# Hybrid block kernel: scaling of the second group's input, the layer norm's mean and x's second load, each at another place

## Chip, cores and metric

One core of a Trainium2 chip runs the whole program. The metric is the device time of one execution in microseconds (us), the median of several. One profiled execution stands beside it, with a record of each instruction on TensorE (PE), VectorE (DVE), ScalarE (ACT), GpSimd (POOL) and of each transfer. SyncE (SP) only issues transfers.

## What is computed

For 512 tokens of width 2048, all in float32:

```
a = rmsnorm(x, norm_mix_g);  z = a @ w_in      # conv GLU input | q | k | v | gate logits of two branches
y_attn = banded_sink_attention(q, k, v, sinks) @ w_attn_out
y_conv = silu(layernorm(causal depthwise conv, 31 taps, of GLU)) @ w_conv_out
h = x + (sigmoid(g_conv) * y_conv + sigmoid(g_attn) * y_attn) @ w_out
xn = rmsnorm(h, norm_ffn_g)
s  = scores of (xn @ peer_w_q) against 128 keys, 8 heads x 2 halves -> top 16 x top 16 -> 16 experts a head
h  = h + sum over 128 experts of gelu(u_tab[e] . xn) * gate * v_tab[e]
out = rmsnorm(h, final_norm_g)
```

## The kernel before

**Two groups.** The tokens are four blocks of 128. Group 1 (`g1`, n = 0) is block 0, 128 columns wide; group 2 (`g2`, n = 1) is blocks 1 to 3, 384 columns wide. TensorE does the dense part of `g1`, then that of `g2`. The dense part is 106 units; a unit is 16 matmuls of the program (32 in the trace) with one weight tile of 1 MB, which SP loads into one of four slots of `raw` as soon as the unit four before has freed it. The units run: keys, values and queries; GLU with the attention between its units; branch 0 of the mix (attention, `U_A` = 26); branch 1 (convolution, `U_B` = 50); the product with `w_out` (`U_OUT` = 74); the expert queries (`U_PQ` = 90).

**The mix.** `MIX_ORDER` walks gate 0, gate 1, branch 0, gate 2, branch 1, and so on to gate 7, branch 6, branch 7: a gate is two units from `aT`, a branch one unit from `OT` (attention) or `uT` (convolution). ScalarE takes a gate's sigmoid, and VectorE multiplies in `products` and so frees banks 2 and 3 of PSUM for the next branch unit.

**Layer norm of the convolution.** VectorE adds up eight tiles (`layer_norm(g, 0)`, L916), TensorE spreads the mean with one matmul (`ln_mean`, L422, bank 2), ScalarE copies it out, VectorE subtracts it (part 1, L920), ScalarE squares, TensorE sums the squares (`ln_var`, L429), ScalarE takes the root, VectorE multiplies (part 2, L930), ScalarE applies Silu. Branch unit 0 of branch 1 waits for Silu.

**Input of group 2.** `input_T(g2)` stands behind branch unit 3 of `g1`'s branch 1. ScalarE squares the three rows of x (L1072), VectorE scales them (L599), TensorE transposes them (L309), ScalarE and VectorE copy them out. Their loads stand on SP's queue behind units `U_B` + 2, + 4 and + 6.

**Expert rows.** Each of 128 experts of a block costs a gathered row of `u_tab` (VectorE L690) and one of `v_tab` (L701), 1 MB each over 128 partitions, which POOL gathers into a ring of seven slots. Block 0's 256 rows are laid into `g2`'s dense part; blocks 1 to 3 follow it, once `g2`'s queries have given their experts.

**The order on VectorE** is fixed when the program is built. `until(t)` puts taps of the convolution (`step_taps`, L855) and expert rows (`step_rows`) one by one ahead of the next dense step for as long as a modelled clock is below that step's due time. Four of five turns try a tap first. In `g1` there are only taps. `choose` (L637 to L663) picks the experts of one head.

**x again.** `g2.h` lies over `g2.aT`. The three blocks of x are loaded into it once the last gate has read `aT`: one transfer of 3 MB on SP's queue between the loads of `w_out` (L1324), for which VectorE waits before the first addition of `w_out`'s result (L1014).

Of the kernel before, what the change touches and what calls it, by code (L numbers as in the profile page):

```python
# [15 lines left out]
P = 128  # L16
TB = 4
# [20 lines left out]
NW = 4  # L38
# [112 lines left out]
def build(nc, x, norm_mix_g, w_in, conv_dw_w, conv_dw_b, conv_ln_g, conv_ln_b, w_conv_out, attn_sinks,  # L151
          w_attn_out, w_out, norm_ffn_g, peer_w_q, peer_sub_keys, peer_u, peer_v, final_norm_g, out):
    ctx = ExitStack()
    with ctx:
# [89 lines left out]
        def of_block(m):  # L244
# [8 lines left out]
        consts_loaded, g2b_loaded, gfin_loaded, sk_loaded, x_reloaded = (  # L253
            sem(n) for n in ("consts_loaded", "g2b_loaded", "gfin_loaded", "sk_loaded", "x_reloaded"))
# [35 lines left out]
        def _(pe):  # L290
# [141 lines left out]
            def mix(g, branch):  # L432
                i = (U_A, U_B)[branch]
                for what, it in MIX_ORDER:
                    tag = (what, g.n, branch, it)
                    if what == "gate":
                        for u in range(2):
                            unit(g, i, 0, tag, [g.aT[:, u * UK + k, :] for k in range(UK)], u == 0, u == 1)
                            i += 1
                            if branch and (it, u) == (0, 0):  # L440
                                ln_mean(g)
                            if branch and (it, u) == (1, 0):
                                ln_var(g)
                    else:
                        if branch:
                            pe.wait_ge(silu_done, CC * (g.n + 1))
                        acts = [g.uT[:, k, 0:g.t] if branch else g.OT[:, k, :] for k in range(UK)]
                        unit(g, i, 2, tag, acts, True, True)
                        i += 1
                        if branch and g.n == 0 and it == 3:  # L450
                            input_T(g2)
# [99 lines left out]
        def _(v):  # L551
# [41 lines left out]
            def input_T(g):  # L593
                v.wait_ge(x_squared, g.blocks[-1] + 1)
                root_mean(g, 0, g.n + 1)
                v.wait_ge(inv_done, g.n + 1)
                for m in range(g.nb):
                    at = g.stat(9)[0] + m
                    v.tensor_scalar(g.xs[:, m, :], (H0[:, :] if g.n == 0 else g.xs[:, m, :]), stat[:, at:at + 1], None, ALU.mult)\  # L599
                     .then_inc(scaled, 1)  # L600
                if g.n == 0:
                    v.wait_ge(free[4], 1)
                evacuate_T(g, "xT", g.aT, g1T)
# [193 lines left out]
            clock = 0.0  # L797
# [149 lines left out]
            def dense(g):  # L947
# [33 lines left out]
                for branch in range(2):  # L981
                    u = (U_A, U_B)[branch]
                    if branch:
                        while taps is not None:
                            step_taps()
                        layer_norm(g, 0)
                        clock += 7 * fast
                    for what, it in MIX_ORDER:
                        here = ("mix", branch, what, it)
                        u += 2 if what == "gate" else 1  # L990
                        if branch and (what, it) == ("gate", 0):
                            until(u * us - 0.6 * us)
                            layer_norm(g, 1)
                            dense_op(0, 8 * fast)
                        elif branch and (what, it) == ("gate", 1):
                            until(u * us - 0.6 * us)
                            layer_norm(g, 2)
                            dense_op(u * us - 0.6 * us, 8 * fast + g.t / 150)
                        elif what == "branch":
# [3 lines left out]
                            if branch and g.n == 0 and it == 3:  # L1003
                                input_T(g2)
                if g.n:
                    v.wait_ge(x_reloaded, 16)
                for og in range(D // UC):
                    here = ("out", og)
                    for m in range(g.nb):
                        t = us * (U_OUT + 2 * og + 1 + (m + 1) / g.nb)  # L1010
                        until(t)
                        h = g.h[:, m, og * UC:(og + 1) * UC]
# [37 lines left out]

            input_T(g1)
# [18 lines left out]
        def _(act):  # L1070
# [14 lines left out]
            def input_T(g):  # L1085
# [6 lines left out]
                root(g, 0, g.n + 1)  # L1092
# [44 lines left out]
            def layer_norm(g, part):  # L1137
# [5 lines left out]
                if part == 2:  # L1143
# [6 lines left out]
                    act.activation(g.rstd, g.rstd, ACT.Sqrt).then_inc(lnstd_done, 1)  # L1150
                    for c in range(CC):
# [4 lines left out]
            def dense(g):  # L1156
# [35 lines left out]
                for branch in range(2):  # L1192
                    for what, it in MIX_ORDER:
                        if what == "gate":
                            if branch and it < 2:
                                layer_norm(g, it + 1)
# [51 lines left out]

            input_T(g1)
# [35 lines left out]
        def _(sp):  # L1285
# [26 lines left out]
            for n in range(2 * UNITS):  # L1312
# [5 lines left out]
                if n in (U_B + 2, U_B + 4, U_B + 6):  # L1318
                    m = (n - U_B) // 2
# [3 lines left out]
                if i == U_OUT - 2 + NW:  # L1323
                    sp.dma_start(g2.h[:, :, :], xt[:, 1:, :]).then_inc(x_reloaded, 16)  # L1324
# [35 lines left out]
```

## Time and profile before

| | |
|---|---|
| median of 3 runs | 3669.88 us (3669.75 to 3671.27) |
| the profiled execution | 3671.65 us, its span 3669.9 us |
| busy of the span | PE 59%, DVE 77%, ACT 7%, POOL 26% |
| HBM read | 1308.8 MB, of which gathers 1073.8 MB; mean 358 GB/s |

Group 1's dense part runs to about 458 us, group 2's to about 1727 us, and blocks 1 to 3 of the experts run from there to the end. Read the chain of work that ended last for what bounds a stage; a busy share is a mean over stages of different kinds.

### The profile page before, as it was taken

The numbers are of one execution on the slowest core, as the hardware profiler recorded it, in microseconds if no ns is written. First come the engines' busy times: TensorE is split into PE (matmuls) and PEld (weight loads), VectorE is DVE, ScalarE is ACT, GpSimd is POOL, SyncE is SP. The second block draws the span as 40 slices with busy tenths as digits, with TensorE's granted clock in tenths as the row PEclk, the third lists the DMA queues.
The fourth block names the chain that finished last, engine by engine and source line by source line (L and its number), as shares of the span: only waits on it lengthen the run. The fifth ranks groups of instructions, "written<-read, shape, count | busy, mean of one in ns | idle before, by whom it ended". The sixth has DMA issues, their size and how long they took to land.

```text
span 3669.9 us, 23325 instructions
## 1 busy us (share of the span) xinstructions
PE 2170.4 (59%) x8363; PEld 1372.9 (37%) x8363; DVE 2809.8 (77%) x3528; ACT 266.3 (7%) x597; POOL 972.2 (26%) x1032
## 2 busy tenths in 40 slices
PE   8989988999999688899000265500026550003565
PEld 8988855655555357765000022200012220001221
DVE  2711394678987858766999988899998889998776
ACT  2120101320020000010000000000000000000000
POOL 0000031011222323200333333333333334333332
PEclk9999999999999898999555577755557775556777
DMA  8887896558889999952799999999999999999998
GB/s 284 270 297 241 277 393 257 173 206 294 301 311 407 417 360 416 398 210 69 323 428 427 427 427 428 427 411 427 427 418 427 427 427 416 427 427 428 427 427 342
DMA packets 371602, 1314.54 MB, mean 358 GB/s; under 512 B 20208, under 2 KB 237600, under 8 KB 238624
## 3 DMA queue, kind: packets, MB, share of 16 engines
q0 software_dynamic: 147456, 1073.81, 70.3%
q1 hardware_dynamic: 224032, 239.25, 19.8%
q8 instruction: 66, 1.08, 0.1%
q14 instruction: 48, 0.39, 0.0%
HBM read 1308.79 MB, written 4.19 MB: 358 GB/s over the span
## 4 chain that ended last, share of the span: by engine, by line
PE 45%; DMA 36%; DVE 14%; issue 2%; POOL 1%; ACT 1%; another core or an unknown queue 1%; DVEq 0%; POOLq 0%; SPq 0%; ACTq 0%
PE PS L326 33%; DMA ring<-in_peer_u,idx 17%; DMA ring<-in_peer_v,idx 14%; DVE ring L690 8%; PE PS L543 6%; PE PS L465 4%; DVE PS L701 3%; DMA raw<-in_w_out 2%; DMA raw<-in_w_in 1%; POOL ring L1281 1%; DMA B<-in_x 1%; PE PS L309 1%; DMA raw<-in_peer_w_q 0%; PE PS L368 0%
## 5 line engine op out<-in xcount | busy, mean ns | idle before, releaser
L543 PE MATMUL PS<-ring,O 128*128 128x512 f32 x768 | 557.7, 893 | 1359.8 <-DMA ring<-in_peer_v,idx 1359.8
L690 DVE SCALAR_TENSOR_TENSOR ring<-ring,PS 128x2048 f32<-128x2048 f32 x512 | 1160.5, 2285 | 52.1 <-DMA ring<-in_peer_u,idx 32.7
L701 DVE SCALAR_TENSOR_TENSOR PS<-ring,hact,PS 128x2048 f32<-128x2048 f32 x412 | 970.2, 2355 | 200.6 <-DMA ring<-in_peer_v,idx 144.0
L1281 POOL DMA_INDIRECT ring<-in_peer_u,idx x512 | 491.8, 960 | 1746.1 <-DVE ring L690 1210.5
L543 PEld LDWEIGHTS PS<-ring,O 128*128 128x128 f32 x768 | 213.5, 292 | 1703.3 <-DMA ring<-in_peer_v,idx 1442.2
L1281 POOL DMA_INDIRECT ring<-in_peer_v,idx x512 | 479.4, 936 | 922.0 <-DVE PS L701 427.2
L326 PE MATMUL PS<-B,raw 128*128 128x384 f32 x1856 | 621.3, 494 | 38.1 <-DMA raw<-in_w_in 37.0
L326 PEld LDWEIGHTS PS<-B,raw 128*128 128x128 f32 x1856 | 353.9, 193 | 287.5 <-DMA raw<-in_w_in 39.7
L326 PE MATMUL PS<-ring,raw 128*128 128x128 f32 x2880 | 335.3, 279 | 11.6 <-DMA raw<-in_peer_w_q 5.2
L326 PEld LDWEIGHTS PS<-ring,raw 128*128 128x128 f32 x2880 | 331.5, 196 | 14.1 <-DMA raw<-in_peer_w_q 5.3
L465 PE MATMUL PS<-raw,A 128*128 128x256 f32 x768 | 179.4, 398 | 31.7 <-DMA raw<-in_w_out 20.1
L465 PEld LDWEIGHTS PS<-raw,A 128*128 128x128 f32 x768 | 154.0, 201 | 57.3 <-DMA raw<-in_w_out 21.8
L326 PE MATMUL PS<-A,raw 128*128 128x384 f32 x512 | 166.5, 486 | 1.1 <-ACT U L1214 1.1
L855 DVE SCALAR_TENSOR_TENSOR M<-U,vecs,M 128x384 f32<-128x384 f32 x232 | 128.2, 613 | 1.5 <-DVE U L905 0.3
L326 PEld LDWEIGHTS PS<-A,raw 128*128 128x128 f32 x512 | 96.7, 190 | 67.1 <-issue 1.4
L326 PE MATMUL PS<-U,raw 128*128 128x384 f32 x256 | 88.2, 503 | 18.0 <-issue 17.5
L1239 ACT ACTIVATE O<-ident,hact 128x128 f32<-128x128 f32 x96 | 37.5, 400 | 799.0 <-PE PS L543 797.9
L938 DVE TENSOR_TENSOR ring<-PS,ring 128x128 f32<-128x128 f32 x32 | 9.0, 290 | 109.3 <-PE PS L326 109.3
L326 PE MATMUL PS<-O,raw 128*128 128x384 f32 x256 | 83.7, 486 | 0.0
L875 DVE SCALAR_TENSOR_TENSOR A<-negdist,PS 128x256 f32<-128x256 f32 x48 | 17.0, 417 | 85.3 <-PE PS L368 85.3
L326 PEld LDWEIGHTS PS<-U,raw 128*128 128x128 f32 x256 | 50.0, 197 | 55.3 <-issue 23.8
L1105 ACT ACTIVATE hact<-hid 128x128 f32<-128x128 f32 x4 | 1.2, 309 | 902.8 <-DVE gates L679 902.8
(217 smaller groups left out, 1190.3 us busy)
## 6 DMA issues: line engine op xcount, KB each, us to landing
raw<-in_w_in SPq DMA_DIRECT2D x116, 1024.0 KB, 6.3
raw<-in_w_out SPq DMA_DIRECT2D x32, 1024.0 KB, 7.9
raw<-in_peer_w_q SPq DMA_DIRECT2D x32, 1024.0 KB, 5.5
raw<-in_w_attn_out SPq DMA_DIRECT2D x16, 1024.0 KB, 6.3
raw<-in_w_conv_out SPq DMA_DIRECT2D x16, 1024.0 KB, 7.9
ring<-in_peer_u,idx POOLq DMA_INDIRECT x512, 14.5
ring<-in_peer_v,idx POOLq DMA_INDIRECT x512, 12.4
A<-in_x SPq DMA_DIRECT2D x3, 1024.0 KB, 9.7
```

Of the source, the lines that this page charges most:

```text
L309: ins = pe.transpose(PS[:, bank, at + j * P:at + (j + 1) * P], src, ident[:, :])
L326: ins = pe.matmul(PS[:, bank + b, 0:g.t], raw[:, s, k, b * P:(b + 1) * P], acts[k], start=start and k == 0, stop=stop and k == UK - 1)
L465: ins = pe.matmul(PS[:, m, 0:UC], g.mixT[:, u * UK + k, m * P:(m + 1) * P], raw[:, s, k, :], start=u == 0 and k == 0, stop=u == 1 and k == ...
L543: ins = pe.matmul(PS[:, b, :], diag[:, j % DG, :], ring[:, s, b * 512:(b + 1) * 512], start=j == 0, stop=j == HK // VP - 1)
L690: v.scalar_tensor_tensor(out=ring[:, s, :], in0=ring[:, s, :], scalar=1.0, in1=xy, op0=ALU.mult, op1=ALU.mult, accum_out=hid[:, n:n + 1]). ...
L701: v.scalar_tensor_tensor(out=xy, in0=ring[:, s, :], scalar=hact[:, n:n + 1], in1=xy, op0=ALU.mult, op1=ALU.add).then_inc(slot_used[s], 1)
L855: v.scalar_tensor_tensor(out=g.uT[:, c, 0:g.t] if k == TAPS - 1 else g.acc[:, j, :], in0=src, scalar=w, in1=g.acc[:, j, :], op0=ALU.mult, ...
L875: ins = v.scalar_tensor_tensor(out=g.Sc[:, b, j, lo:], in0=negdist[:, lo:], scalar=SLOPES[HG * hg + j], in1=PS[:, bank, at + lo:at + 2 * P ...
L938: v.tensor_tensor(sg if branch else to, PS[:, 2 + j, 0:g.t], sg, ALU.mult).then_inc(free[2 + j], 1)
L1105: act.activation(hact[:, :], hid[:, :], ACT.Gelu_apprx_tanh).then_inc(gelu_done, 1)
L1239: act.activation(diag[:, j % DG, :], ident[:, :], ACT.Copy, scale=hact[:, n:n + 1]).then_inc(diag_built, 1)
L1281: pool.indirect_dma_start(ring[:, s, :], None, table[0], bass.IndirectOffsetOnAxis(idx[:, m, n:n + 1], 0)).then_inc(gathered[s], 16)
```

## The change

Three edits. (1) `input_T` is split: `input_squares(g2)`, the root and `input_scale(g2)` run in `g1`'s branch 0 (behind branch units 2 and 3), the transposes stay; x's loads move from `U_B` + 2, 4, 6 to `U_A` + 2, 4, 6. (2) In both groups the rest of the taps and the sum of the mean come at gate 7 of branch 0, `ln_mean` between branch units 6 and 7 of branch 0, and `ln_var` behind the first unit of gate 0 of branch 1. (3) x's second load is three transfers on ScalarE's queue, and VectorE waits for each block by itself.

```diff
@@ TensorE, mix
                             if branch and (it, u) == (0, 0):
-                                ln_mean(g)
-                            if branch and (it, u) == (1, 0):
                                 ln_var(g)
...
+                        if branch == 0 and it == 6:
+                            ln_mean(g)
@@ VectorE, dense
-                    if branch:
-                        while taps is not None:
-                            step_taps()
-                        layer_norm(g, 0)
-                        clock += 7 * fast
...
-                        if branch and (what, it) == ("gate", 0):
-                            until(u * us - 0.6 * us)
+                        if (branch, what, it) == (0, "gate", 7):
+                            while taps is not None:
+                                step_taps()
+                            layer_norm(g, 0)
+                            clock += 7 * fast
+                        elif (branch, what, it) == (0, "branch", 7):
                             layer_norm(g, 1)
                             dense_op(0, 8 * fast)
-                        elif branch and (what, it) == ("gate", 1):
+                        elif branch and (what, it) == ("gate", 0):
                             until(u * us - 0.6 * us)
                             layer_norm(g, 2)
...
+                            if g.n == 0 and (branch, it) == (0, 3):
+                                input_scale(g2)
+                            if g.n == 0 and (branch, it) == (1, 3):
                                 input_T(g2)
-                if g.n:
-                    v.wait_ge(x_reloaded, 16)
...
+                        if g.n and og == 0:
+                            v.wait_ge(x_reloaded[g.blocks[m]], 16)
@@ ScalarE, dense (the squares and the root of layer_norm move from part 2 to part 1)
-                            if branch and it < 2:
-                                layer_norm(g, it + 1)
+                            if branch and it == 1:
+                                layer_norm(g, 2)
...
+                        elif branch == 0 and it == 7:
+                            layer_norm(g, 1)
+                        elif branch == 0 and g.n == 0 and it == 2:
+                            input_squares(g2)
+                        elif branch == 0 and g.n == 0 and it == 3:
+                            root(g2, 0, 2)
                         at(g, "mix", branch, what, it)
+                if g.n:
+                    act.wait_ge(unit_done, g.unit0 + U_OUT - 2)
+                    for bi, m in enumerate(g.blocks):
+                        act.dma_start(g.h[:, bi, :], x[0, m * P:(m + 1) * P, :]).then_inc(x_reloaded[m], 16)
@@ SP
-                if n in (U_B + 2, U_B + 4, U_B + 6):
-                    m = (n - U_B) // 2
+                if n in (U_A + 2, U_A + 4, U_A + 6):
+                    m = (n - U_A) // 2
...
-                if i == U_OUT - 2 + NW:
-                    sp.dma_start(g2.h[:, :, :], xt[:, 1:, :]).then_inc(x_reloaded, 16)
```

VectorE in group 2, around gate 7 of branch 0, before. `A<-PS,M` are the products of one branch unit (here units 6 and 7), `M<-U` and `U<-U` are taps, `ring,hid<-ring` are expert rows, `L916` is the sum of the mean; a head's choice of experts stands just ahead of the first row.

```order
L855 SCALAR_TENSOR_TENSOR M<-U,vecs,M 128x384 x4
L690 SCALAR_TENSOR_TENSOR ring,hid<-ring,PS 128x2048
L938 TENSOR_TENSOR A<-PS,M 128x384 x2
L855 SCALAR_TENSOR_TENSOR M<-U,vecs,M 128x384 x4
L690 SCALAR_TENSOR_TENSOR ring,hid<-ring,PS 128x2048
L855 SCALAR_TENSOR_TENSOR M<-U,vecs,M 128x384 x2
L855 SCALAR_TENSOR_TENSOR U<-U,vecs,M 128x384 x2
L690 SCALAR_TENSOR_TENSOR ring,hid<-ring,PS 128x2048
L938 TENSOR_TENSOR A<-PS,M 128x384 x2
L916 TENSOR_TENSOR M<-U 128x384
L916 TENSOR_TENSOR M<-M,U 128x384 x6
```

The same engine after the change, from the products of branch unit 5 (first row) to the start of a head's choice of experts. Behind that choice (14 rows) stand the products of unit 6, then the subtraction of the mean.

```order
L941 TENSOR_TENSOR A<-PS,M 128x384 x2
L858 SCALAR_TENSOR_TENSOR M<-U,vecs,M 128x384 x30
L858 SCALAR_TENSOR_TENSOR U<-U,vecs,M 128x384 x2
L919 TENSOR_TENSOR M<-U 128x384
L919 TENSOR_TENSOR M<-M,U 128x384 x6
L693 SCALAR_TENSOR_TENSOR ring,hid<-ring,PS 128x2048 x3
L640 TENSOR_TENSOR cand<-top 128x256
```

The last 32 taps and the sum of the mean have moved from behind the products of units 6 and 7 to ahead of those of unit 6.

TensorE in group 2 before: gate 7 with branch units 6 and 7 of branch 0 are the first two rows, L422 is `ln_mean`, L429 is `ln_var`, `U,raw` is the first unit that waits for Silu.

```order
L326 MATMUL PS<-B,raw 128x384 x32
L326 MATMUL PS<-O,raw 128x384 x32
L326 MATMUL PS<-B,raw 128x384 x16
L422 MATMUL PS<-M,lnmean 128x384
L326 MATMUL PS<-B,raw 128x384 x32
L429 MATMUL PS<-M,lnmean 128x384 x8
L326 MATMUL PS<-B,raw 128x384 x16
L326 MATMUL PS<-U,raw 128x384 x16
```

After:

```order
L327 MATMUL PS<-B,raw 128x384 x32
L327 MATMUL PS<-O,raw 128x384 x16
L423 MATMUL PS<-M,lnmean 128x384
L327 MATMUL PS<-O,raw 128x384 x16
L327 MATMUL PS<-B,raw 128x384 x16
L430 MATMUL PS<-M,lnmean 128x384 x8
L327 MATMUL PS<-B,raw 128x384 x48
L327 MATMUL PS<-U,raw 128x384 x16
```

`ln_mean` now stands between the two branch units, and three units instead of one lie between `ln_var` and the unit that waits for Silu; group 1 has the same order with its own sizes.

## Rows read from the trace of the kernel before

**Rows 1.** The page: DMA share in 40 slices, and the chain by engine.

```profile
DMA  8887896558889999952799999999999999999998
...
PE 45%; DMA 36%; DVE 14%; issue 2%; POOL 1%; ACT 1%; another core or an unknown queue 1%; DVEq 0%; POOLq 0%; SPq 0%; ACTq 0%
```

**Rows 2.** Windows: us; PE, PEld, DVE, ACT, POOL busy; clock; DMA; GB/s.

```profile
1180.00:1220.00 40.00, 37.63 (x117) 21.81 (x115) 38.54 (x20) 3.25 (x5) 14.05 (x15) 1.00 1.02 417
...
1290.00:1312.00 22.00, 22.00 (x65) 12.86 (x64) 10.87 (x8) 0.00 (x0) 2.81 (x3) 0.93 0.66 221
...
1345.00:1363.00 18.00, 17.94 (x83) 15.85 (x84) 0.00 (x0) 0.00 (x0) 0.00 (x0) 1.00 1.03 402
...
1600.00:1720.00 120.00, 120.00 (x413) 73.46 (x412) 79.14 (x388) 5.91 (x12) 6.57 (x7) 1.00 0.40 141
```

**Rows 3.** Timeline of TensorE in group 1: start, us, what, idle before.

```profile
230.02 37.63 PE L326 MATMUL PS<-ring,raw 128*128 128x128 f32 x320 [2.09 <-ACT ring L1153]
275.96 6.97 PE L309 MATMUL PS<-ident,A 128*128 128x128 f32 x48 [8.31 <-DVE A L599]
282.77 35.90 PE L326 MATMUL PS<-ring,raw 128*128 128x128 f32 x320
```

**Rows 4.** Windows of group 1, same columns.

```profile
190.00:210.00 20.00, 20.00 (x182) 20.00 (x181) 1.46 (x5) 1.11 (x4) 0.00 (x0) 1.00 0.92 297
...
230.00:240.00 10.00, 9.98 (x74) 9.98 (x75) 0.98 (x4) 1.71 (x3) 0.00 (x0) 0.83 0.70 230
...
270.00:280.00 10.00, 4.04 (x23) 4.04 (x24) 5.56 (x8) 3.70 (x7) 0.00 (x0) 0.66 0.22 76
```

**Rows 5.** The chain in group 1: start, us, what.

```profile
264.39 1.90 ACT B L1072 x2
...
272.23 3.69 DVE A L599 x3
```

**Rows 6.** Transfers issued in 200 to 215 us: count, size, median us to landing.

```profile
raw<-in_w_in SPq DMA_DIRECT2D x3, 1024.0 KB, 5.2
A<-in_x SPq DMA_DIRECT2D x2, 1024.0 KB, 8.5
```

**Rows 7.** Timeline of VectorE in group 2, gate 7 of branch 0.

```profile
1004.62 0.56 DVE L938 TENSOR_TENSOR A<-PS,M 128x384 f32<-128x384 f32 x1 [1.63 <-PE PS L326]
...
1022.64 0.42 DVE L637 TENSOR_TENSOR cand<-top 128x256 f32<-128x256 f32 x1
...
1028.84 2.20 DVE L855 SCALAR_TENSOR_TENSOR M<-U,vecs,M 128x384 f32<-128x384 f32 x4
...
1033.16 0.56 DVE L938 TENSOR_TENSOR A<-PS,M 128x384 f32<-128x384 f32 x1
```

**Rows 8.** VectorE by line, 995 to 1062 us.

```profile
L690 DVE SCALAR_TENSOR_TENSOR ring<-ring,PS 128x2048 f32<-128x2048 f32 x13 | 29.5, 2283 | 0.2 <-DVE A L938 0.2
L855 DVE SCALAR_TENSOR_TENSOR M<-U,vecs,M 128x384 f32<-128x384 f32 x34 | 18.8, 614 | 0.1
L916 DVE TENSOR_TENSOR M<-M,U 128x384 f32<-128x384 f32 x6 | 3.4, 558 | 0.2
```

**Rows 9.** Timeline of TensorE in group 2.

```profile
1024.99 20.80 PE L326 MATMUL PS<-O,raw 128*128 128x384 f32 x64
...
1055.95 0.81 PE L422 MATMUL PS<-M,lnmean 128*128 128x384 f32 x2
...
1093.60 10.48 PE L326 MATMUL PS<-U,raw 128*128 128x384 f32 x32
```

**Rows 10.** TensorE after a short wait, early in group 2.

```profile
524.70 12.28 PE L326 MATMUL PS<-B,raw 128*128 128x384 f32 x32 [3.21 <-DMA raw<-in_w_in]
```

**Rows 11.** VectorE and TensorE in group 2: waits for ScalarE, x and VectorE.

```profile
1157.86 0.29 DVE L768 TENSOR_TENSOR hact<-hact,gates 128x128 f32<-128x128 f32 x1 [13.52 <-ACT hact L1105]
...
1363.16 12.19 DVE L701 SCALAR_TENSOR_TENSOR PS<-ring,hact,PS 128x2048 f32<-128x2048 f32 x5 [18.20 <-DMA B<-in_x]
...
1375.89 54.87 PE L465 MATMUL PS<-raw,A 128*128 128x256 f32 x240 [9.87 <-DVEq L1017]
```

More of the change, by code:

```diff
@@ L252, in build @@
         x_loaded = [sem(f"x_loaded{m}") for m in range(TB)]
-        consts_loaded, g2b_loaded, gfin_loaded, sk_loaded, x_reloaded = (
-            sem(n) for n in ("consts_loaded", "g2b_loaded", "gfin_loaded", "sk_loaded", "x_reloaded"))
+        consts_loaded, g2b_loaded, gfin_loaded, sk_loaded = (
+            sem(n) for n in ("consts_loaded", "g2b_loaded", "gfin_loaded", "sk_loaded"))
+        x_reloaded = [sem(f"x_reloaded{m}") for m in range(TB)]
         pool_const, dve_const = sem("pool_const"), sem("dve_const")
@@ L591, in evacuate_T, with input_scale @@
                     v.tensor_scalar(to[:, k, :], PS[:, bank, 0:g.t], scale[:, k:k + 1], None, ALU.mult).then_inc(free[bank], 1)
-            def input_T(g):
+            def input_scale(g):
                 v.wait_ge(x_squared, g.blocks[-1] + 1)
@@ L600, in input_T @@
                      .then_inc(scaled, 1)
+            def input_T(g):
                 if g.n == 0:
@@ L998, in dense @@
                             dense_op(u * us - 0.6 * us, 8 * fast + g.t / 150)
-                        elif what == "branch":
+                        if what == "branch":
                             until(u * us)
@@ L1002, in dense @@
                             dense_op(u * us, (4 if branch else 2) * fast)
-                            if branch and g.n == 0 and it == 3:
+                            if g.n == 0 and (branch, it) == (0, 3):
+                                input_scale(g2)
+                            if g.n == 0 and (branch, it) == (1, 3):
                                 input_T(g2)
-                if g.n:
-                    v.wait_ge(x_reloaded, 16)
                 for og in range(D // UC):
@@ L1049, in all_rows @@
                     yield from block_rows(m)
+            input_scale(g1)
             input_T(g1)
@@ L1083, in evacuate_T, with input_squares @@
                     act.activation(to[:, k, :], PS[:, bank, 0:g.t], ACT.Copy, scale=scale[:, k:k + 1]).then_inc(free[bank], 1)
-            def input_T(g):
+            def input_squares(g):
                 for bi, m in enumerate(g.blocks):
@@ L1091, in input_T @@
                     squares(m, H0[:, :] if g.n == 0 else g.xs[:, bi, :], g.xjunk, stat[:, at:at + 1], x_squared)
-                root(g, 0, g.n + 1)
+            def input_T(g):
                 if g.n == 0:
@@ L1142, in layer_norm @@
                     act.sem_inc(free[2], 1)
-                if part == 2:
                     for c in range(CC):
@@ L1150, in layer_norm @@
                     act.activation(g.rstd, g.rstd, ACT.Sqrt).then_inc(lnstd_done, 1)
+                if part == 2:
                     for c in range(CC):
@@ L1247, in final_norm @@
                 act.activation(stat[:, c + 2:c + 3], stat[:, c + 1:c + 2], ACT.Sqrt).then_inc(fin_std, 1)
+            input_squares(g1)
+            root(g1, 0, 1)
             input_T(g1)
```

## Prediction, on record before the changed kernel was run

> **What bounds the kernel now.** I read the page first: the chain that ended last is 45% TensorE and 36% DMA, and the DMA row shows two regimes [rows 1]. In the first half it changes from slice to slice; from slice 21 on it stands at 9 (gathers for blocks 1 to 3). So no single engine bounds the whole. Those last 1900 us hang on one event, the end of group 2's queries, and nothing in the change touches them; if group 2's dense part ends earlier or later by some us, the end moves by as much. What stands between is a stretch with room: from 1600 to 1720 us TensorE is busy 120.00 of 120 us and DMA only 0.40 [rows 2]. The question is therefore what the change does to the path up to 1727 us, which has three parts.
>
> Then I read TensorE's timeline of group 1, where TensorE sets the pace: a unit takes 3.59 us (35.90 us for ten) and weights come at 297 GB/s with DMA 0.92 busy [rows 3, 4]. The reader is to see two waits in branch 1, 2.09 us for Silu (L1153) and 8.31 us for the scaling (L599) [rows 3].
>
> Then group 2. To 1217 us TensorE has no wait in the mix worth naming, and VectorE is the busy engine behind it. From there to 1555 us DMA is full with block 0's gathers (share 1.02, 417 GB/s) [rows 2], and TensorE waits for weight tiles that share DMA with them. That is the part in which a wait removed need not be time gained.
>
> **The scaling of group 2's input.** The 8.31 us are a chain in series: three squares on ScalarE of 1.90 us each and the root, from 264.39 to 272.23, then three scalings on VectorE in 3.69 us [rows 5]. After the change all of that runs in branch 0, between sigmoids that come every three units (3 x 3.59 = 10.8 us). The squares' 5.7 us fit into that beside two short sigmoids, and VectorE has no taps left there by the time of branch unit 3, so I cost the work moved at nothing. The cover gone, it would be at most the 8.31 us again. Gain: **-8.3**. Behind such a wait TensorE's clock is also lower: 0.66 over 270 to 280 us, where the transposes took 6.97 us [rows 3, 4]; at full clock they could lose up to 0.34 x 6.97 = 2.4, but the copies out hold them too, so between 0 and -2.4, I take **-1.2**.
>
> **Its loads, moved.** Three loads of 1 MB now stand on SP's queue in branch 0, each with the next weight tiles of `w_in` and `w_attn_out` queued behind it, and TensorE waits for those. A weight tile lands in 5.2 us, an x block in 8.5 [rows 6]. A tile is asked for three units ahead (10.8 us), so it has 5.5 us to spare. Three x blocks delay the queue by at most 3 x (8.5 - 5.2) = 9.9 us; over six units (21.5 us) the 8% of DMA that is free [rows 4] gives back 1.7. That is 2.7 beyond the spare as an upper bound and 0 as the lower one, since at their old place TensorE shows no wait on weights behind them [rows 3]. I take **+0.8**, nearer to the row of the same transfers.
>
> **The mean, in group 1.** Three units instead of one lie between `ln_var` and the unit that waits for Silu, 7.2 us more, so the 2.09 us go. New is a wait of branch unit 7 until ScalarE has copied the mean out of bank 2; no row shows it. It is above 0 and below the 0.81 us that the whole larger `ln_mean` took [rows 9]; 0.5, a little above the middle. That is -1.6. The ten units from 230.02 took 37.63 instead of 35.90, with the clock at 0.83 over 230 to 240 us [rows 3, 4]; without the wait I expect no fall, another -1.7. Together **-3.3**. Sum of group 1: -8.3 - 1.2 + 0.8 - 3.3 = **-12.0**.
>
> **The mean, in group 2.** Here nothing is removed: `ln_mean` lies between units without a wait, and so does the Silu unit at 1093.60 [rows 9]. But VectorE's work is put closer together. After the products of branch unit 5 (end 1004.62 + 0.56 = 1005.2) it must do, ahead of the products of unit 6: 32 taps at 18.8/34 = 0.55 us (17.7), seven additions at 0.56 (3.9), three rows at 29.5/13 = 2.27 (6.8) and a head's choice, 1022.64 to 1028.84 (6.2) [rows 7, 8]. That ends at 1039.8, and the first product frees bank 2 at 1040.4; before, that product began at 1033.16 [rows 7]. TensorE ends branch unit 6 at 1024.99 + 20.80/2 = 1035.4 [rows 9] and needs bank 2 for `ln_mean`. So a wait of 5.0 us appears, and with the copy 0.5: 5.5. Queued behind it on TensorE is branch unit 7 and all that follows, SP's weight loads with it.
>
> After such a short wait the clock falls: 3.21 us of idling in front of a unit of 12.28 us [rows 10], where the same unit takes 10.40 [rows 9]. That adds 1.9, together **+7.4**. The Trainium skill's TensorE: Matmul & The Clock Gate (the section on the HAM clock gate) says that the array is throttled unless activity releases it; the row agrees, and this speaks against placing a wait of 5 us into a stretch without one.
>
> How much of it reaches the end? VectorE starts block 0's v rows after a wait of 13.52 us for ScalarE, which stands behind a sigmoid in branch 1 [rows 11], so this start goes with TensorE, in full. But DMA is the limit behind it, and in the meantime has used the time to bring weights ahead. Between all (7.4) and half (3.7); I take **+5.4**.
>
> **x's second load.** VectorE waited 18.20 us for it, and TensorE then 9.87 for bank 0 [rows 11]. Upper bound of the gain: 18.2. But over 1345 to 1363 us DMA ran at share 1.03 and 402 GB/s, against 417 when full [rows 2]: the wait cost DMA (1 - 402/417) x 18 = 0.6 us of its work. The gathers, weights and x are the same bytes afterwards, so VectorE's free 18 us will mostly be waited out elsewhere, for weights. Lower bound 0; I take **-1.0**, by the DMA row. The three issues on ScalarE hold nothing back, as it has no work there up to the transposes of h. DMA: Bandwidth & Descriptors in the Trainium skill (Issuing engines are not separate DMA queues) has it that transfers from any engine run on the same 16 DMA engines. By that rule the edit gives what SP saves in issuing and no more, and a sum with the wait gained in full would be wrong.
>
> **Sum.** -12.0 + 5.4 - 1.0 = **-7.6 us**. Against the profiled execution's own 3671.65 that is 3664.1; that execution lies 1.8 above the median 3669.88, so the forecast is **3662 us**.
>
> **Rivals.**
>
> (B) x's wait is gained in full or for the most part. For it: it stands on the chain, and 221 GB/s over 1290 to 1312 us [rows 2] show that DMA had idle time nearby. Against: that hole is ahead of the load. Time: -12.0 + 5.4 - 18.2 = -24.8, 3645; half of it, 3654.
>
> (C) Group 2 takes back what group 1 gains: the 7.4 in full, and x on a queue of its own goes beside the first `w_out` tiles instead of behind them, 3.1 MB at 417 GB/s = 7.5 us later for the out stage. Time: -12.0 + 7.4 + 7.5 = +2.9, 3673. With half of the 7.5 it is 3669. For it: tiles already come late there. Against: the same bytes were ahead of later tiles before.
>
> (D) Slower: weight tiles in group 1 wait behind x. If each of the three x blocks holds SP's queue for its whole 8.5 us, that is 25.5 - 5.5 + 1.9 = 21.9 instead of 0.8, in all -7.6 + 21.1 = +13.5, 3683. It decides from about 16 us of such waits on. Against: the same three loads in branch 1 did not do it.
>
> (E) The scaling is not what the transposes waited for, or is late again, as ScalarE's root waits for VectorE: -8.3 - 1.2 fall away, +1.9, 3672.
>
> **Chances.** Forecast (3656 to 3668) 0.55, of it 0.31 below 3662.5 and 0.24 above; B 0.17; C 0.17; E 0.03; D 0.08. A change of 0.2% (7.3 us) is about what a measurement of this kernel can tell from none. Faster by over 0.2%: 0.31 + 0.17 = 0.48; within: 0.24 + 0.17 + 0.03 = 0.44; slower: 0.08. The range for 8 in 10 is 3648 to 3671: it leaves out D, E and the ends of B and C. The forecast's own range is 3656 to 3668.
>
> **What the profile after must show.** In group 1 no wait ahead of the 48 transposes and none for Silu, these transposes some 12 us earlier; waits on weights between 115 and 150 us of under 3 us. In group 2 a wait of about 5 us between branch units 6 and 7 of branch 0 with a lower clock behind it, its products of unit 6 late. In the out stage no wait of VectorE for x, and waits of TensorE for weights of a like sum. Wrong would be the forecast if that sum changes by more than 5 us either way, as the x term would then not be about DMA bytes, or if VectorE reaches unit 6 in time.

## The result, and the profile after

| | median us | lowest to highest | runs |
|---|---|---|---|
| before | 3669.97 | 3664.52 to 3674.08 | 10 |
| after | 3679.19 | 3677.22 to 3688.27 | 10 |

The ratio after to before is 1.0026, with a 95% interval of 1.0018 to 1.0034: the changed kernel is slower by 9 us (7 to 12). The forecast was 3662 with a range up to 3671. The profiled execution after took 3678.09 us, its span is 3676.3. Line numbers of the changed kernel are one to three higher or lower than before (the unit is L327, the products L941, the expert rows L693).

**Group 1 went as forecast.** TensorE's timeline after (start, us, what, idle before in brackets):

```profile
203.59 0.39 PE L423 MATMUL PS<-ring,lnmean 128*128 128x128 f32 x2
204.48 7.38 PE L327 MATMUL PS<-ring,raw 128*128 128x128 f32 x64 [0.50 <-ACTq L1148]
...
214.98 46.86 PE L327 MATMUL PS<-ring,raw 128*128 128x128 f32 x416
261.68 5.40 PE L310 MATMUL PS<-ident,A 128*128 128x128 f32 x48
266.92 23.28 PE L327 MATMUL PS<-ring,raw 128*128 128x128 f32 x207
```

Against [rows 3] the 2.09 us for Silu and the 8.31 us for the scaling are gone, and the transposes take 5.40 instead of 6.97. The copy of the mean costs 0.50. The unit behind the transposes starts at 266.92 instead of 282.77, 15.85 earlier; 3.8 of these were there at 112 us already, where this comparison scatters by as much without the change (last section), so the change gave 12.0. The moved loads of x show in one place:

```profile
146.31 13.89 PE L327 MATMUL PS<-ring,raw 128*128 128x128 f32 x122 [0.69 <-DMA raw<-in_w_attn_out]
```

**Group 2.** The same timeline from branch unit 6 of branch 0 on, which begins at 1006.44 (before: 1024.99, [rows 9]; TensorE comes 18.55 us early). `issue` in brackets means that the profile names nothing that the engine waited for:

```profile
1006.44 10.48 PE L327 MATMUL PS<-O,raw 128*128 128x384 f32 x32
1021.39 1.62 PE L423 MATMUL PS<-M,lnmean 128*128 128x384 f32 x2 [4.47 <-DVE A L941]
1023.73 12.48 PE L327 MATMUL PS<-O,raw 128*128 128x384 f32 x32 [0.72 <-ACTq L1148]
...
1083.37 10.48 PE L327 MATMUL PS<-U,raw 128*128 128x384 f32 x32
...
1119.98 12.15 PE L327 MATMUL PS<-U,raw 128*128 128x384 f32 x32 [5.48 <-issue]
1137.63 23.88 PE L327 MATMUL PS<-B,raw 128*128 128x384 f32 x64 [5.50 <-DMA raw<-in_w_in]
1161.35 8.87 PE L327 MATMUL PS<-U,raw 128*128 128x384 f32 x27
```

The first three rows are the forecast wait: 4.47 for bank 2, 0.72 with the copy, and a unit of 12.48 instead of 10.40. Up to the unit at 1083.37 group 2 has lost 8.3 of the 18.55 us. Then come two waits that the forecast did not have, 5.48 and 5.50 us, with slower units behind them (12.15 and 23.88 where 10.48 and 20.80 are the undisturbed ones). They cost 16 us more. The profile calls the first one `issue`; it ends at 1119.98, and the `w_conv_out` tile that SP asked for at 1083.57 took 36.3 us to land, so both are waits for weights. VectorE in the same place (start, us, what, idle before):

```profile
1020.70 1.02 DVE L941 TENSOR_TENSOR A<-PS,M 128x384 f32<-128x384 f32 x2
1023.57 3.84 DVE L923 TENSOR_TENSOR U<-U,M 128x384 f32<-128x384 f32 x8 [1.86 <-ACT M L1146]
...
1031.16 0.56 DVE L941 TENSOR_TENSOR A<-PS,M 128x384 f32<-128x384 f32 x1 [3.75 <-PE PS L327]
1036.32 0.56 DVE L941 TENSOR_TENSOR A<-PS,M 128x384 f32<-128x384 f32 x1 [4.60 <-PE PS L327]
...
1052.61 0.56 DVE L926 TENSOR_SCALAR M<-PS 128x384 f32<-128x384 f32 x1 [4.46 <-PE PS L430]
...
1163.69 0.29 DVE L771 TENSOR_TENSOR hact<-hact,gates 128x128 f32<-128x128 f32 x1 [22.27 <-ACT hact L1111]
```

The products of unit 6 come at 1020.70. Behind them VectorE stands four times, 14.7 us in all, for ScalarE and for TensorE (before, in the same place: 1.87, 0.41 and 6.92, in all 9.2). No expert row stands between the first three waits, five stand between the third and the fourth. The v rows of block 0 start at 1163.7 after a wait of 22.27 us for gelu; before, it was 1157.86 after 13.52 [rows 11]. So where TensorE had been 18.55 us ahead, the v rows are 5.8 behind.

DMA tells the rest. Windows of 90, 80, 40 and 350 us (columns as in [rows 2]) that begin 30 us ahead of branch unit 6 and end with the out stage, before and after:

```profile
994.99:1084.99 90.00, 89.92 (x278) 52.05 (x277) 77.51 (x116) 11.48 (x19) 18.82 (x19) 1.00 0.86 322
1084.99:1164.99 80.00, 80.00 (x250) 46.90 (x249) 59.55 (x62) 11.51 (x18) 19.67 (x21) 1.00 0.98 380
1164.99:1204.99 40.00, 40.00 (x126) 23.52 (x125) 38.43 (x21) 2.27 (x3) 14.74 (x16) 1.00 1.02 416
1204.99:1554.95 349.96, 283.68 (x1064) 213.12 (x1062) 257.30 (x146) 2.95 (x6) 95.51 (x103) 0.90 1.00 397
```

```profile
976.44:1066.44 90.00, 84.74 (x252) 48.14 (x251) 73.27 (x117) 14.25 (x22) 12.45 (x13) 0.96 0.66 236
1066.44:1146.44 80.00, 69.02 (x200) 39.65 (x199) 58.24 (x61) 6.44 (x11) 23.42 (x25) 0.94 1.03 412
1146.44:1186.44 40.00, 40.00 (x125) 23.52 (x124) 21.96 (x14) 2.57 (x4) 7.49 (x8) 1.00 0.76 281
1186.44:1555.98 369.54, 305.58 (x1139) 224.64 (x1137) 281.13 (x156) 5.21 (x9) 104.33 (x112) 0.91 1.00 399
```

In the first 90 us GpSimd issues 13 transfers instead of 19 (the count beside POOL): six rows at 1 MB, put off. VectorE is busy 73.27 us there instead of 77.51, so its longer waits explain 4 us of that; for the rest its order has other work of the layer norm and some taps in this stretch in place of rows. DMA moves 236 GB/s instead of 322. In the next 80 us four of the six are made good, 25 issues instead of 21, DMA full, and the weight tiles share it. Tiles asked for between 1080 and 1140 us, before and then after (count, size, median us to landing):

```profile
raw<-in_w_in SPq DMA_DIRECT2D x3, 1024.0 KB, 23.9
raw<-in_w_conv_out SPq DMA_DIRECT2D x2, 1024.0 KB, 21.3
```

```profile
raw<-in_w_in SPq DMA_DIRECT2D x3, 1024.0 KB, 36.4
raw<-in_w_conv_out SPq DMA_DIRECT2D x2, 1024.0 KB, 36.3
```

A tile is asked for three units ahead, 31 us; 24 us are in time, 36 are not. And while VectorE stands 22 us for gelu, the ring of seven slots is full and DMA sinks to 281 GB/s.

**The out stage.** VectorE's wait of 18.20 for x is gone, and TensorE's waits on weights are these:

```profile
1381.67 12.76 PE L466 MATMUL PS<-raw,A 128*128 128x256 f32 x48 [9.93 <-DMA raw<-in_w_out]
1403.41 63.94 PE L466 MATMUL PS<-raw,A 128*128 128x256 f32 x288 [8.98 <-DMA raw<-in_w_out]
1471.26 12.31 PE L466 MATMUL PS<-raw,A 128*128 128x256 f32 x48 [3.92 <-DMA raw<-in_w_out]
1487.83 12.31 PE L466 MATMUL PS<-raw,A 128*128 128x256 f32 x48 [4.25 <-DMA raw<-in_w_out]
1502.60 41.71 PE L466 MATMUL PS<-raw,A 128*128 128x256 f32 x192 [2.45 <-DMA raw<-in_w_out]
```

Their sum is 29.5 us. Before, the waits for weights were 6.36, 4.22, 4.72 and 4.86, in all 20.2; only with the 9.87 for bank 0 [rows 11] is the old sum, 30.0, like the new one. The stage ends at 1555.98 against 1554.95, the last unit of the queries starts at 1731.69 against 1727.56, and the span ends 6.4 later; the last 2.3 of these arise among the gathers of blocks 1 to 3.

### The profile page after: what moved, and what is told of

It is laid out like the page before. It is cut to its first block, busy times and chain, and to the rows that moved or that the text cites. A ratio compares the mean times of both kernels' runs of the same rounds, so it can differ in the third digit from the quotient of the medians.

```text
span 3676.3 us, 23331 instructions
## 1 busy us (share of the span) xinstructions
PE 2158.1 (59%) x8363; PEld 1362.6 (37%) x8363; DVE 2810.3 (76%) x3528; ACT 267.9 (7%) x598; POOL 972.1 (26%) x1032
## 4 chain that ended last, share of the span: by engine, by line
PE 41%; DMA 37%; DVE 17%; issue 2%; another core or an unknown queue 1%; POOL 1%; ACT 1%; DVEq 0%; POOLq 0%; ACTq 0%
PE PS L327 31%; DMA ring<-in_peer_u,idx 17%; DMA ring<-in_peer_v,idx 13%; DVE ring L693 8%; DVE PS L704 5%; PE PS L544 4%; PE PS L466 4%; DMA raw<-in_w_out 2%; DMA raw<-in_w_in 2%; DMA raw<-in_peer_w_q 2%; POOL ring L1299 1%; DVE M L858 0%; PE PS L369 0%; PE PS L399 0%
## 5 line engine op out<-in xcount | busy, mean ns | idle before, releaser
L544 PE MATMUL PS<-ring,O 128*128 128x512 f32 x768 | 545.3, 876 | 1374.4 <-DMA ring<-in_peer_v,idx 1374.4
L693 DVE SCALAR_TENSOR_TENSOR ring<-ring,PS 128x2048 f32<-128x2048 f32 x512 | 1160.4, 2286 | 52.7 <-DMA ring<-in_peer_u,idx 29.7
L327 PE MATMUL PS<-B,raw 128*128 128x384 f32 x1856 | 625.3, 496 | 40.0 <-DMA raw<-in_w_in 38.9
L327 PEld LDWEIGHTS PS<-B,raw 128*128 128x128 f32 x1856 | 355.8, 194 | 291.8 <-DMA raw<-in_w_in 42.5
L327 PE MATMUL PS<-ring,raw 128*128 128x128 f32 x2880 | 330.4, 277 | 10.5 <-DMA raw<-in_peer_w_q 5.0
L327 PEld LDWEIGHTS PS<-ring,raw 128*128 128x128 f32 x2880 | 326.3, 193 | 13.2 <-DMA raw<-in_peer_w_q 5.2
L327 PE MATMUL PS<-A,raw 128*128 128x384 f32 x512 | 168.2, 490 | 2.6 <-DMA raw<-in_peer_w_q 2.6
L327 PEld LDWEIGHTS PS<-A,raw 128*128 128x128 f32 x512 | 97.4, 192 | 69.4 <-issue 4.5
L327 PE MATMUL PS<-U,raw 128*128 128x384 f32 x256 | 90.0, 512 | 22.6 <-issue 22.0
L941 DVE TENSOR_TENSOR ring<-PS,ring 128x128 f32<-128x128 f32 x32 | 9.0, 291 | 105.9 <-PE PS L327 105.9
L327 PE MATMUL PS<-O,raw 128*128 128x384 f32 x256 | 85.9, 495 | 0.7 <-ACTq L1148 0.7
L327 PEld LDWEIGHTS PS<-U,raw 128*128 128x128 f32 x256 | 50.9, 201 | 61.0 <-issue 30.3
```

The costliest lines, as they stand in the source:

```text
L327: ins = pe.matmul(PS[:, bank + b, 0:g.t], raw[:, s, k, b * P:(b + 1) * P], acts[k], start=start and k == 0, stop=stop and k == UK - 1)
L544: ins = pe.matmul(PS[:, b, :], diag[:, j % DG, :], ring[:, s, b * 512:(b + 1) * 512], start=j == 0, stop=j == HK // VP - 1)
L693: v.scalar_tensor_tensor(out=ring[:, s, :], in0=ring[:, s, :], scalar=1.0, in1=xy, op0=ALU.mult, op1=ALU.mult, accum_out=hid[:, n:n + 1]). ...
L941: v.tensor_tensor(sg if branch else to, PS[:, 2 + j, 0:g.t], sg, ALU.mult).then_inc(free[2 + j], 1)
```

## The experiments

Times are medians of the rounds, each with the kernel before on the same chip. Theory A, formed from the trace: VectorE's new order bunches the expert rows, their gathers hold the weight tiles back, and these waits (some 16 us) pass to the end in full, as does the wait for bank 2. Theory H came after eight runs: the stretch up to the out stage's end is bound by DMA, so what counts is the time in which DMA isn't used.

**The scaling alone** (the other two parts as in the kernel before):

```diff
-                            if branch and g.n == 0 and it == 3:
+                            if g.n == 0 and (branch, it) == (0, 3):
+                                input_scale(g2)
+                            if g.n == 0 and (branch, it) == (1, 3):
                                 input_T(g2)
...
-                if n in (U_B + 2, U_B + 4, U_B + 6):
+                if n in (U_A + 2, U_A + 4, U_A + 6):
```

> Only the first edit: group 2's input squared and scaled in group 1's attention mix, its loads earlier; the layer norm and x's second load as before. Theory A (the edits of group 1 gain what its trace shows, and the stretch with full DMA passes it on): the wait of 8.3 us and the slow clock behind it go, -9 to -12 us against the kernel before. Rival R (the stretch in which DMA is full sets the time of group 2's out stage whatever comes ahead, so time gained in group 1 is lost there): 0, within 3 us.

Measured 3661.03 against 3671.41, ratio 0.9972 (0.9963 to 0.9981): -10. The prediction's own terms for this part are -8.3 - 1.2 + 0.8 = -8.7. So the stretch behind, in which DMA is full, passes on what group 1 gains.

**The layer norm alone, in both groups:**

> Only the second edit, in both groups: the layer norm's mean in the attention mix. Theory A (in group 2 the wait for bank 2 costs 8 us, and the 24 expert rows that now come almost back to back behind the layer norm starve TensorE of weight tiles for another 16): -4 in group 1, +24 in group 2, +20 us in all, 15 to 25. Rival Q (the loss comes from x's loads on a queue of their own; the second edit costs its wait of 8 us at most): +2 to +5.

Measured 3690.39, ratio 1.0060 (1.0047 to 1.0073): +19 by the medians, +22 by the ratio. The whole loss is in this part. Its trace has the same three waits, 10 to 12 us later, since the scaling's gain is missing; the second and third are:

```profile
1130.44 12.25 PE L328 MATMUL PS<-U,raw 128*128 128x384 f32 x32 [4.26 <-issue]
1148.98 21.34 PE L328 MATMUL PS<-B,raw 128*128 128x384 f32 x61 [6.29 <-DMA raw<-in_w_in]
```

**x's second load alone:**

> Only the third edit: x's second load as three transfers on ScalarE's queue. Theory A: -1 to -5 us (the out stage ended 4 us earlier by the trace, of which later waits for peer_w_q gave back some). Rival B of the prediction: -18 us. Rival Q: +5 to +10 us.

Measured 3667.60 against 3671.41, ratio 0.9998 (0.9986 to 1.0010): nothing that can be told from none (the medians lie 3.8 apart, but its twelve runs scatter from 3662.94 to 3686.22). Rival B falls: 18.20 us of waiting were worth at most 5.

**The change with the layer norm moved in group 1 only:**

```diff
+early = LN_EARLY[g.n]
+if branch and not early:
+    while taps is not None:
+        step_taps()
+    layer_norm(g, 0)
+    clock += 7 * fast
...
+if not early and branch and what == "gate" and it < 2:
+    until(u * us - 0.6 * us)
+    layer_norm(g, it + 1)
+    dense_op(u * us - 0.6 * us if it else 0, 8 * fast + (g.t / 150 if it else 0))
```

(`LN_EARLY` is `(True, False)` here; TensorE and ScalarE follow it.)

> All three edits, but the second in group 1 alone; group 2's layer norm stays as before. Theory A: -10 from the scaling, -4 from group 1's mean, -4 to 0 from x: -14 to -18 us against the kernel before, 22 to 27 below the changed kernel. Rivals R and Q: no better than the kernel before, within 3 us.

Measured 3659.73 against 3671.41, ratio 0.9977 (0.9965 to 0.9989). Against the changed kernel's ratio, taken against other runs of the kernel before, that is 0.0049 less, 18 us (13 to 23): this is what the early mean in group 2 costs. TensorE in it has no wait between 1040 and 1170 us, although DMA is as full there as in the changed kernel (407 to 418 GB/s from 1080 to 1140).

**Gathers of 64 partitions**, to take bytes away from the bunch:

```diff
+ps = P // 2 if m == 0 and part == 0 and n >= HK - 24 else P
-pool.indirect_dma_start(ring[:, s, :], None, table[0],
-                        bass.IndirectOffsetOnAxis(idx[:, m, n:n + 1], 0))
+pool.indirect_dma_start(ring[0:ps, s, :], None, table[0],
+                        bass.IndirectOffsetOnAxis(idx[0:ps, m, n:n + 1], 0))
```

> The changed kernel; the gathers of block 0's u rows 104 to 127 fetch 64 of 128 partitions, so that each of these 24 gathers moves half its bytes. Left out: the upper 64 tokens' rows in these 24 gathers; every instruction keeps its place and VectorE still works on whole rows. Only the stretch up to 1180 us is to be read, as the end profits from the missing bytes. Theory A (the weight tiles of 1083 to 1115 us come late because the packets of closely spaced gathers stand beside theirs): weight tiles in 1080 to 1140 land in 10 to 20 us instead of 36, the two waits of TensorE for weights at 1119.98 and 1137.63 (5.48 and 5.50 us) shrink to under 1 us in all, and the v rows start some 10 to 16 us earlier than 1163.7. The wait for bank 2 ahead of the mean (4.47) stays. Rival S (SP issues the tiles late because TensorE frees the buffers late, so bytes do not matter): both waits stay at 4 to 6 us.

Measured, by its trace alone: the tiles land no sooner, and TensorE waits 15.31 us for weights in one place instead of 5.48 and 5.50. The edit did not do what it was to do (window 1080 to 1140 us, and the landings):

```profile
1080.00:1140.00 60.00, 51.04 (x159) 29.72 (x157) 50.60 (x52) 3.25 (x5) 19.43 (x22) 0.94 1.03 249
```

```profile
raw<-in_w_in SPq DMA_DIRECT2D x3, 1024.0 KB, 45.6
raw<-in_w_conv_out SPq DMA_DIRECT2D x2, 1024.0 KB, 34.3
```

DMA is as busy as ever (1.03) at 249 GB/s: three fifths of the bytes took the same time. So this run doesn't decide between A and S. It fits tiles that are held back by how long DMA is taken, and not by the number of bytes.

**Every second gather made a transfer of 1 KB**, which gives the time back too:

```diff
+if m == 0 and part == 0 and n >= HK - 24 and n % 2:
+    pool.dma_start(ring[0:1, s, 0:256], table[0][0:1, 0:256]).then_inc(gathered[s], 16)
+    continue
```

> The changed kernel; of block 0's u rows 104 to 127 every second gather is replaced by a transfer of 1 KB into the same slot. Left out: the data of these 12 rows; VectorE still works on all of them, in the same order. Only the stretch up to 1180 us is to be read. If gathers' bytes hold the weight tiles back (A): the tiles land in under 12 us, TensorE has no wait for weights between 1100 and 1160 us, and the v rows start 8 to 16 us earlier than 1163.7. If the tiles are late for another reason: both waits stay at 4 to 6 us.

```profile
raw<-in_w_in SPq DMA_DIRECT2D x4, 1024.0 KB, 8.0
raw<-in_w_conv_out SPq DMA_DIRECT2D x2, 1024.0 KB, 8.1
```

The tiles land in 8.0 us instead of 36.4, the waits are gone, and the v rows start at 1151.6, 12.1 us earlier. That much of A is shown: the gathers hold the tiles back. But look at the end: the out stage ends at 1559.53, and from branch unit 6 to there it is 549.5 us, exactly as in the changed kernel, although 12 gathers fewer were made. Neither the waits nor the bytes, taken away, made this one trace shorter.

**The rows spread** (9, 8, 10 between the products instead of 12, 12, 3):

```diff
 dense_op(u * us - 0.6 * us, 8 * fast + g.t / 150)
+if g.n:
+    clock += 9.1
...
 dense_op(u * us, (4 if branch else 2) * fast)
+if g.n and branch and it < 2:
+    clock += 9.1 if it == 0 else -18.2
```

> The changed kernel; VectorE's expert rows behind group 2's layer norm are ordered 9, 8, 10 between the products instead of 12, 12, 3; same instructions, nothing else moves. Theory A (rows that follow each other too closely fill DMA and starve the weight tiles): the two waits of TensorE for weights (11 us, with slow clock behind them some 16 us) go or fall to under 4 us; 3663 to 3670, ratio to the kernel before 0.998 to 1.000. Rival T (the tiles are late because TensorE and VectorE both fell behind at the bank 2 wait, the bunching is not the cause): same time as the changed kernel, 3676 to 3682.

Measured 3673.81 against 3670.31, ratio 1.0013 (0.9999 to 1.0026): 5 us better than the changed kernel, within an uncertainty of 6. The two waits are gone, and the v rows start at 1153.88 after 0.38 us of waiting. But A had 3663 to 3670. The next rows of TensorE show where it went:

```profile
1184.80 12.25 PE L328 MATMUL PS<-U,raw 128*128 128x384 f32 x32 [4.45 <-issue]
1205.07 5.34 PE L328 MATMUL PS<-B,raw 128*128 128x384 f32 x9 [8.02 <-DMA raw<-in_w_in]
```

The waits come back some 50 us later, and a third one of 7.71 at 1225.54. The bytes still had to be moved.

**The products of unit 6 ahead of the rows and the choice:**

```diff
 layer_norm(g, 0)
 clock += 7 * fast
+if g.n:
+    clock = max(clock, (u + 1) * us)
```

> The changed kernel; in group 2 VectorE does the products of branch unit 6 directly behind the sum of the layer norm, ahead of three expert rows and the head's choice. Theory A: the wait of TensorE ahead of the mean (4.47 us) and its slow clock go, some 6 to 8 us; the rows are still bunched behind the layer norm, so waits for weights of about 11 us stay; 3669 to 3675, ratio 1.000 to 1.001. Rival U (the wait for bank 2 is the one root, the late weight tiles follow from it): all of the loss goes, 3655 to 3662.

Measured 3663.52 against 3670.31, ratio 0.9982 (0.9970 to 0.9994): 16 us better than the changed kernel (11 to 21), and faster than the kernel before. The wait for bank 2 is gone, the waits for weights are still there:

```profile
1113.68 12.25 PE L328 MATMUL PS<-U,raw 128*128 128x384 f32 x32 [4.24 <-issue]
1132.22 22.43 PE L328 MATMUL PS<-B,raw 128*128 128x384 f32 x64 [6.28 <-DMA raw<-in_w_in]
```

Both theories missed: A by 5 us and more, and U has no place for the waits that stayed, though its time, up to 3662, lies within the interval of the ratio (3659 to 3668).

But this edit does more than its text says. It moves the modelled clock ahead, and so fewer expert rows are laid into group 2's dense part. Block 0's v rows behind the end of the out stage, first in the changed kernel and then here (end at 1530.60):

```profile
1572.67 7.28 DVE L704 SCALAR_TENSOR_TENSOR PS<-ring,hact,PS 128x2048 f32<-128x2048 f32 x3
1580.40 12.20 DVE L704 SCALAR_TENSOR_TENSOR PS<-ring,hact,PS 128x2048 f32<-128x2048 f32 x5 [0.46 <-DVE PS L704]
```

```profile
1547.29 17.11 DVE L705 SCALAR_TENSOR_TENSOR PS<-ring,hact,PS 128x2048 f32<-128x2048 f32 x7
1564.85 12.19 DVE L705 SCALAR_TENSOR_TENSOR PS<-ring,hact,PS 128x2048 f32<-128x2048 f32 x5 [0.46 <-DVE PS L705]
```

Twelve instead of eight (eight in the kernel before too): four rows of 1.05 MB have left the stretch in which DMA is full for one in which it has room (share 0.91 over the 40 us behind 1530.60, 0.63 over the 60 us after that). At 417 GB/s four rows are 10 us, an estimate of the most that this can be worth. So of the 16 us an unknown part comes from these rows, and the run does not show that the wait for bank 2 is the whole loss or that the waits for weights cost nothing. Its twelve runs spread from 3649 to 3675, and the profiled one (span 3647.4) is the quickest, so the late part of its trace is no measure of its median.

**Scaling and x, the layer norm as before:**

> The scaling edit and x's second load of the change; the layer norm as in the kernel before in both groups. Theory A: -10 to -12 of the scaling alone and 0 to -1 of x: 3658 to 3662, ratio 0.996 to 0.998. With the layer norm of group 1 in place as well it was 3659.7; the difference is the worth of that third edit, by the prediction -3, by theory A 0 to -4.

Measured 3661.75 against 3670.31, ratio 0.9975 (0.9965 to 0.9985). The layer norm in group 1 adds nothing measurable to it (0.9977 with it). In the trace with it the transposes of group 1 start at 263.63, in that of the scaling alone at 265.44: 1.8 us, which the end doesn't show.

**Both reorderings together:**

> The changed kernel with both reorderings of VectorE in group 2: the products of branch unit 6 ahead of the rows and the choice, and the rows behind the layer norm in runs of 9, 8, 14. Theory H (what the mean in group 2 costs has two parts: TensorE's wait for bank 2 with its clock, some 7 us, and DMA time left unused while VectorE takes no expert rows, first during the taps and then during the long wait for gelu): the first part goes and the second hole goes, the first hole stays; 3655 to 3664, ratio 0.996 to 0.998, no wait for weights between 1100 and 1160 us. Theory A as it stood (both waits for weights are the loss, and they go): 3650 to 3655. If the two reorderings did the same thing: no better than the products first alone, ratio 0.998.

Measured 3667.73 against 3671.26, ratio 0.9993 (0.9982 to 1.0004): 12 us better than the changed kernel (7 to 17), but not better than the products first alone. It has twelve v rows behind the out stage as well, so the two differ by the spreading alone, and that brought nothing (+4, within 6). No wait for weights before 1170, then 2.83, 10.10, 7.37, 7.52. H had 3655 to 3664 and missed; that 14 rows in the end stand ahead of the v rows' start is a possible reason, not tested.

**The taps flushed early, the layer norm as before:**

```diff
+elif not early and what == "gate":
+    if g.n and (branch, it) == (0, 7):
+        while taps is not None:
+            step_taps()
```

> The kernel before; in group 2 the remaining taps are flushed ahead of the products of branch unit 6 of branch 0, the layer norm stays where it was. Seven rows that stood among the taps come right behind them. Theory H: VectorE takes no rows for some 17 us, DMA is less busy there, TensorE's bank 2 is freed late as well but nothing asks for it yet; +2 to +8 us, 3672 to 3678. Rival V (only the layer norm's new place ahead of the rows matters): within 2 us of the kernel before.

Measured 3670.05 against 3671.26, ratio 0.9999 (0.9990 to 1.0008). The rival V holds, H's step missed: the taps in one piece cost nothing. The rows come directly behind them, and GpSimd issues 19 transfers in the first 90 us as before. What puts rows off is the layer norm among the products.

**What the traces add up to.** Take the stretch of the windows above (from 30 us ahead of branch unit 6 to the out stage's end). Unused time of DMA is a window's length times (1 - GB/s / 417), 417 being the full rate of [rows 2]:

| kernel | length us | MB | unused in 90 us | next 80 | next 40 | rest | sum |
|---|---|---|---|---|---|---|---|
| before | 560.0 | 215.0 | 20.5 | 7.1 | 0.1 | 16.8 | 44.5 |
| taps flushed early | 560.8 | 214.6 | 21.2 | 6.9 | 0.4 | 17.7 | 46.1 |
| layer norm in group 1 only | 558.7 | 213.1 | 22.9 | 5.6 | 0.1 | 19.2 | 47.8 |
| after | 579.5 | 212.9 | 39.1 | 1.0 | 13.0 | 16.0 | 69.0 |
| layer norm alone | 582.7 | 214.6 | 39.1 | 0.8 | 11.2 | 17.0 | 68.0 |
| rows spread | 575.9 | 214.7 | 39.3 | 6.9 | -0.2 | 14.9 | 60.9 |
| both reorderings | 571.8 | 211.3 | 41.7 | 6.9 | -0.1 | 16.5 | 64.9 |
| products first | 551.8 | 209.4 | 41.7 | 0.8 | 1.5 | 5.7 | 49.7 |
| every second gather 1 KB | 579.5 | 204.4 | 44.2 | 18.2 | 4.6 | 22.1 | 89.2 |

A length is its bytes at the full rate plus the unused time, so the table proves nothing by itself; it says where a length comes from. After against before: 18.6 in the first 90 us, -6.1, 12.9, -0.8, and 2.1 MB fewer (-5.0), in all +19.5. Every kernel with the early mean in group 2 and all its gathers loses 19 to 21 us in the first 90 us, with or without the wait for bank 2. The rows spread take away the second hole and leave DMA idle earlier instead, 8.1 us net, of which 4.3 go to 1.8 MB that are left to move. The last row warns against reading unused time as a price: 8.5 MB fewer, 20 us at the full rate, became unused time, and the length stayed.

The table doesn't settle either why the products first regain 16 us. To the third window they have 9.1 us less unused time than the changed kernel. The rest lies in a stage whose length, from the first v row to the end of the out stage, was 392 to 408 us in eleven traces and 374 in this one; the four rows that have left it are up to 10 us of that, but with both reorderings the same four are gone and the stage took 396. How much is the wait, the rows and the quick run stays open.

## Why the prediction was wrong, step by step

- **Scaling, clock behind it, x's loads** (-8.3, -1.2, +0.8): right. Wait gone, transposes 1.57 us shorter, one wait of 0.69 for weights; the part alone gave -10 for -8.7. Rivals D and E fell.
- **Mean in group 1** (-3.3): the trace gave 2.09 for Silu and no fall of the clock, minus 0.50 for the copy; at the end it can't be told from nothing (+1, within 6). The 1.7 for the clock was no fixed price: behind the same 2.09 the ten units took 37.63 before and 36.00 with the scaling alone.
- **Mean in group 2, the wait itself** (5.0 + 0.5 + 1.9 = 7.4): right in place and size. It was 4.47 + 0.72, and 12.48 - 10.40 = 2.1 of clock, in all 7.3.
- **"How much of it reaches the end?", +5.4: this is the step that failed.** It measured 18 (13 to 23). I had set the bounds at half of 7.4 and all of it, and argued that DMA "in the meantime has used the time to bring weights ahead". The trace shows the opposite: DMA carries weights and expert rows, and the rows are asked for by VectorE; the order of VectorE that makes TensorE wait also puts six rows off, and DMA's unused time in the first 90 us grew by 18.6 us. Behind it tiles came late, and the stretch became 19.5 us longer. The cost of the step, 18 us, is shown by the run without it; that the put-off rows are the path from a wait of 7.3 us to 18 is argued from the traces, and not shown: the products first lose as much there (21.2) and still end below the kernel before, helped by the four rows. I had counted the three rows ahead of the products, as work of VectorE, and never the rows that would stand behind: 5, 12 and 12 in a row instead of 4, 6, 4 and 12. The windows of the trace before were there to be read, DMA at 322 GB/s ahead of 1085 us and at 380 behind; I read DMA in group 2 only from 1180 us on.
- **x's second load** (-1.0): right, as far as can be measured (-0.7, within 4). The sign that I had set for being wrong, though, is met as it was worded: TensorE's waits for weights in the out stage rose by 9.4 us (20.2 to 29.5). The like sum, 29.5 for 30.0, is there only if the wait for bank 0 counts, which the sign did not say; VectorE's free time was waited out for weights, as the step had it. Rival B fell, and so did rival C's 7.5 us for the `w_out` tiles.
- **The rivals.** C had the right sentence, that group 2 takes back what group 1 gains, but with the 7.4 alone; no case held a cost of group 2 above 7.4 there, and so the range ended at 3671.

Terms as measured, by the ratios: scaling and x -9, mean in group 1 +1, mean in group 2 +18, in all +9 or +10; the comparison gave +9.

## What to carry to other kernels

Where a stretch is bound by DMA and one engine's consumption triggers the transfers, an edit to that engine's order is to be looked at in transfers too: count what it issues per window before and after. Missing bytes in a window are a warning that the cost may be larger than the wait; here 18 us instead of 7.3. They are no price: in one trace 20 us of them cost nothing. A wait for weights in such a stretch is a poor measure of loss: removed in one place it came back 50 us later. And where a modelled clock places work, count after each edit what lies on either side of the stage's end: four rows had changed sides in two of these experiments. Moving work earlier was worth its time only where the engine that waits for it sets the pace (the scaling in group 1; the mean there gave nothing that could be measured).

## What the chip showed unexpectedly

- Gathers of 64 partitions instead of 128 carry half the bytes each and free no DMA time: with 15 of them among the transfers DMA moved 249 GB/s at share 1.03, against 411 at 1.03 in the changed kernel over the same 60 us. The Trainium skill's SBUF — State Buffer (Door 1: The DMA port swizzle) says that partitions 0 to 63 cover only half of the 16 ports through which DMA reaches SBUF; the trace agrees, with more of DMA's time for each byte.
- A weight tile of 1 MB landed in 5.3 us where few gathers ran and in 8.0 with every second gather gone. Beside closely spaced ones it took 21 to 24 us and 36, at nearly the same DMA share (0.96 and 1.03): the landing time tells what the share doesn't.
- The clock's price behind a short wait is not fixed. After 4.24 to 5.48 us of idling a unit took 12.15 to 12.92 us instead of 10.48; after 3.21 it took 12.28 in one trace, after 2.83 only 10.56 in another. And the one wait of 2.0 us near 100 us in group 1, the same in every kernel, was followed by 32 matmuls of 5.44 to 5.47 us in eight traces and of 3.84 in five, in no relation to the edits; by 112 us the traces lie up to 4.5 us apart.
